# Gated recurrence of a two-block transformer: decays from split log gates, level masks as predicated copies

## The edit

The log gates `LF` are split once per layer into two fp32r parts, `LFh` (over the place of `kN`) and `LFl` (over that of `LF`), and the spans are copied to fp32r. The decays are then two fp32r matmuls per bank in place of one fp32 matmul. The masked product and the sum over levels go; eight predicated copies, each waiting for the one before, write the wanted entries of each tile from PSUM into `scs`: 64 columns in each of the seven levels (the right halves of the level's blocks) and 128 for the diagonal. The part of `scs` above the diagonal was set to zero once. The state's update comes behind the second copy, and the scores of the next unit wait for all eight.

```diff
-        lmask = sc.take(1024)
+        levels = sc.take(1024).bitcast(mybir.dt.int32)
...
-        AM = sc.take(1024)
+        spanR = at("spanR", M + sc.at, [P, 1024], F32R)
+        sc.take(1024)
...
+        def dve_decay_parts(eng):
+
+            eng.wait_ge(suf_ready, 3)
+            eng.wait_ge(kd_ready, 3)
+            eng.wait_ge(k_back, 4)
+            for b in range(NT):
+                eng.tensor_copy(LFh[:, b, :], LF[:, b, :]).then_inc(lf_parts, 1)
+            for b in range(NT):
+                eng.wait_ge(lf_parts, b + 1)
+                eng.tensor_tensor(LFl[:, b, :], LF[:, b, :], LFh[:, b, :], ALU.subtract).then_inc(lf_parts, 1)
+            eng.wait_ge(span_in, 16)
+            eng.tensor_copy(spanR[:, :], span).then_inc(lf_parts, 1)
+        A_MASKS = 8
...
+                else:
+                    eng.wait_ge(lf_parts, 2 * NT + 1)
                 for half in range(2):
-                    mm = eng.matmul(bank[half][:, :], LF[:, b, h * P:(h + 1) * P],
-                                    span[:, half * 512:half * 512 + 512], start=True, stop=True)
+                    over = spanR[:, half * 512:half * 512 + 512]
+                    eng.matmul(bank[half][:, :], LFh[:, b, h * P:(h + 1) * P], over, start=True, stop=False)
+                    mm = eng.matmul(bank[half][:, :], LFl[:, b, h * P:(h + 1) * P], over, start=False, stop=True)
...
-                    eng.wait_ge(a_mask, 2 * u)
+                    eng.wait_ge(a_mask, 8 * u)
...
-                    if u:
-                        eng.wait_ge(a_sum, u)
-                    for half in range(2):
-                        eng.tensor_tensor(AM[:, half * 512:half * 512 + 512], bank[2 + half][:, :],
-                                          lmask[:, half * 512:half * 512 + 512], ALU.mult).then_inc(a_mask, 1)
-                    if b < NT - 1:
-                        (state's update)
-                    eng.wait_ge(a_mask, 2 * u + 2)
                     if u >= 2:
                         eng.wait_ge(ho_ready, u - 1)
-                    eng.tensor_reduce(scs[:, u % 2, :], AM.rearrange("p (l s) -> p s l", l=8), AX_X,
-                                      ALU.add).then_inc(a_sum, 1)
+                    for l in range(8):
+                        at = (l % 4) * P
+                        of, mine, into = (bank[2 + l // 4][:, at:at + P], levels[:, l * P:(l + 1) * P], scs[:, u % 2, :])
+                        if l < LEVELS:
+                            of, mine, into = (v.rearrange("p (n t h) -> p n t h", t=2, h=P // 2 >> l)[:, :, 1, :]
+                                              for v in (of, mine, into))
+                        if l:
+                            eng.wait_ge(a_mask, 8 * u + l)
+                        eng.copy_predicated(into, mine, of).then_inc(a_mask, 1)
+                        if l == 1 and b < NT - 1:
+                            (state's update)
...
                     dve_hgrn_keys(dve)
+                    dve_decay_parts(dve)
                     dve_proj_N(dve, n_in2 + 14, (1, 3, 4, 5), HV)
```

More of the change, by code:

```diff
@@ L202, in build @@
         kd_ready = sem("kd_ready")
+        lf_parts = sem("lf_parts")
         dec_ready = sem("dec_ready")
@@ L208, in build @@
         a_mask = sem("a_mask")
-        a_sum = sem("a_sum")
         u_ready = sem("u_ready")
@@ L1393, in build @@
         valid = sc.take(1)
+        sc.at = -(-sc.at // 8) * 8
         both_at = sc.at
@@ L1607, in build @@
         HU = HG * NT
-        A_MASKS = 2
+        LFh = at("LFh", M + both_at, [P, NT, 512], F32R)
+        LFl = at("LFl", M + forget_at, [P, NT, 512], F32R)
+        def dve_decay_parts(eng):
[10 more added lines that the diff above has]
+        A_MASKS = 8
         def pe_hgrn(eng):
@@ L1657, in output @@
                 h, b = divmod(u, NT)
-                eng.wait_ge(a_sum, u + 1)
+                eng.wait_ge(a_mask, 8 * u + 8)
                 if b == 0 and h >= 2:
@@ L1746, in queries @@
                 eng.tensor_tensor(QI[:, u % 4, :], E[:, u % 2, LEVELS * P:8 * P], q, ALU.mult).then_inc(q_dec, 1)
+            eng.memset(scs[:, :, :], 0.0).then_inc(c_zero, 1)
             queries(0)
+            eng.wait_ge(c_zero, 1)
             for u in range(HU + 1):
@@ L1774, in dve_hgrn @@
-                    eng.wait_ge(a_mask, 2 * u + 2)
                     if u >= 2:
                         eng.wait_ge(ho_ready, u - 1)
-                    eng.tensor_reduce(scs[:, u % 2, :], AM.rearrange("p (l s) -> p s l", l=8), AX_X,
-                                      ALU.add).then_inc(a_sum, 1)
+                    for l in range(8):
[8 more added lines that the diff above has]
+                        if l == 1 and b < NT - 1:
+                            n = 3 * h + b
+                            eng.wait_ge(u_ready, n + 1)
+                            if n >= 4:
+                                eng.wait_ge(ho_ready, (n - 4) // 3 * NT + (n - 4) % 3 + 2)
+                            if b == 0:
+                                eng.tensor_copy(ST[:, n % 4, :], bank[7][:, 0:P]).then_inc(st_ready, 1)
+                            else:
+                                eng.wait_ge(st_ready, n)
+                                eng.scalar_tensor_tensor(ST[:, n % 4, :], ST[:, (n - 1) % 4, :],
+                                                         E[:, u % 2, 1023:1024], bank[7][:, 0:P],
+                                                         ALU.mult, ALU.add).then_inc(st_ready, 1)
@@ L1985, in dve_nsa @@
             eng.memset(pslot_c[:, :, :, :], 0.0).then_inc(c_zero, 1)
-            eng.wait_ge(c_zero, 1)
+            eng.wait_ge(c_zero, 2)
             def post(u):
```

## The computation

```python
logf = jnp.logaddexp(jnp.log(lb), jnp.log1p(-lb) + jax.nn.log_sigmoid(f_logit.astype(f32)))
k = -jnp.expm1(logf)
bc = jnp.cumsum(to_chunks(logf), axis=3)
def step(state, xs):
    qb, kb, vb, bb = xs
    rel = bb[:, :, :, None, :] - bb[:, :, None, :, :]
    decay = jnp.exp(jnp.where(causal[:, :, None], rel, -jnp.inf))
    scores = jnp.einsum('bhtd,bhsd,bhtsd->bhts', qb, kb, decay)
    o_intra = jnp.einsum('bhts,bhsv->bhtv', scores, vb)
    o_inter = jnp.einsum('bhtd,bhdv->bhtv', qb * jnp.exp(bb), state)
    b_last = bb[:, :, -1:, :]
    k_dec = kb * jnp.exp(b_last - bb)
    new_state = state * jnp.exp(b_last[:, :, 0, :, None]) + jnp.einsum('bhsd,bhsv->bhdv', k_dec, vb)
    return new_state, o_intra + o_inter
```

## Where the time went without the edit

| | |
|---|---|
| time, median of 3 | 3714.95 us (3713.42 to 3717.61) |
| the profiled execution | 3713.38 us, span 3711.6 us, mean granted TensorE clock 0.978 |
| TensorE (PE) busy | 3515.2 us, 95% |
| VectorE (DVE) busy | 1640.3 us, 44% |
| ScalarE (ACT) busy | 1249.8 us, 34% |
| GpSimd (POOL) busy | 1444.4 us, 39% |
| decays, L1620 (both layers) | 128 matmul records, median 592 ns; an fp32 matmul leaves two records |

### Its profile

One profiled execution on the slowest core, in us unless ns is written; L12 is line 12 of the kernel. 1 busy time (PEld: TensorE's weight loads), 2 busy tenths in 40 slices (PEclk: granted clock), 3 DMA queues, 4 the chain that ended last, 5 costly groups with the idle time before them and its releaser, 6 DMA issues. The chain is left out here.

```text
span 3711.6 us, 45111 instructions
## 1 busy us (share of the span) xinstructions
PE 3515.2 (95%) x16148; PEld 2758.6 (74%) x16148; DVE 1640.3 (44%) x2556; ACT 1249.8 (34%) x2114; POOL 1444.4 (39%) x615
## 2 busy tenths in 40 slices
PE   7999899899989998998999999899999899989998
PEld 5888666688868887766888777666888677668886
DVE  4442344644244423355443346854331439643312
ACT  3222346422232223365222342453222342632222
POOL 3444322344434443322444434413445245124443
PEclk9999999999999999999999999999999999999999
DMA  4223311123222333211222231102222220112222
GB/s 149 96 95 99 106 63 40 65 94 101 94 73 96 98 98 109 74 46 48 94 96 96 85 116 58 46 27 76 96 95 98 104 75 29 41 52 96 98 95 89
DMA packets 86352, 307.10 MB, mean 83 GB/s; under 512 B 11173, under 2 KB 11813, under 8 KB 84942
## 3 DMA queue, kind: packets, MB, share of 16 engines
q1 hardware_dynamic: 86222, 305.38, 24.8%
HBM read 301.13 MB, written 4.21 MB: 82 GB/s over the span
## 5 line engine op out<-in xcount | busy, mean ns | idle before, releaser
L298 POOL TENSOR_TENSOR wL<-ring,wH 128x1024 fp32r<-128x1024 f32 (+1 forms) x536 | 1308.3, 2441 | 1976.8 <-ACT wH L290 1976.8
L254 PE MATMUL bank<-hH,wH 128*128 128x512 f32 x2624 | 1048.6, 400 | 87.2 <-DVE hL L383 44.6
L255 PE MATMUL bank<-hL,wH 128*128 128x512 f32 x2624 | 1033.6, 394 | 0.0
L256 PE MATMUL bank<-hH,wL 128*128 128x512 f32 x2624 | 1033.3, 394 | 0.0
L290 ACT ACTIVATE wH<-ring 128x1024 fp32r<-128x1024 f32 (+1 forms) x536 | 563.6, 1052 | 1208.7 <-PE bank L256 1030.4
L254 PEld LDWEIGHTS bank<-hH,wH 128*128 128x128 f32 x2624 | 501.0, 191 | 213.9 <-issue 68.5
L256 PEld LDWEIGHTS bank<-hH,wL 128*128 128x128 f32 x2624 | 499.9, 191 | 106.7
L255 PEld LDWEIGHTS bank<-hL,wH 128*128 128x128 f32 x2624 | 501.2, 191 | 103.1 <-issue 1.4
L254 PE MATMUL bank<-guH,wH 128*128 128x512 f32 x1248 | 490.1, 393 | 2.3 <-ACT early L1091 1.4
L256 PE MATMUL bank<-guH,wL 128*128 128x512 f32 x1248 | 486.2, 390 | 0.0
L255 PE MATMUL bank<-guL,wH 128*128 128x512 f32 x1056 | 410.8, 389 | 0.0
(11 more groups left out here) (243 smaller groups left out, 3652.8 us busy)
## 6 DMA issues: line engine op xcount, KB each, us to landing
ring<-in_w SPq DMA_DIRECT2D x376, 512.0 KB, 3.3
ring<-in_down SPq DMA_DIRECT2D x96, 448.0 KB, 3.1
ring<-in_down SPq DMA_DIRECT2D x48, 512.0 KB, 3.3
ring<-in_next SPq DMA_DIRECT2D x16, 512.0 KB, 3.3
mix<-in_table SPq DMA_DIRECT2D x2, 2560.0 KB
mix<-bias SPq DMA_DIRECT2D x4, 768.0 KB, 5.6
ring<-in_vg SPq DMA_DIRECT2D x8, 280.0 KB, 2.8
xT<-in_xT SPq DMA_DIRECT2D x4, 512.0 KB, 6.8
```

Source lines behind the costliest of these rows:

```text
L254: eng.matmul(out, a, hi, start=first, stop=False)
L255: eng.matmul(out, a, lo, start=False, stop=False)
L256: return eng.matmul(out, b, hi, start=False, stop=last)
L298: eng.tensor_tensor(l[:, 0:width], ring[:, n % NSLOT, 0:width], h[:, 0:width], ALU.subtract).then_inc(w_lo, 1)
```

## Measured

The kernel now needs 0.54% more time.

The changed kernel takes 3737.18 us (median of 5, 3734.27 to 3739.07) where the kernel before took 3715.05 us beside it: slower by 22 us, ratio 1.0054, 95% interval 1.0039 to 1.0069. The forecast was 3687 us, range 3670 to 3708.

What follows compares the result with a forecast made beforehand. TensorE was taken to bound the first 12 units of a layer and VectorE the last four. From 3715 us, 23 for the decays and 8 for the tail came off and 3 for the gate split was added: 3687 us, range 3670 to 3708.

Steps and rivals of the forecast that it cites:

- Step 1: TensorE's decays in units with a projection half: 1.88 us becomes 0.92, 23 us less over 24 units if VectorE keeps up.
- Step 2: VectorE's masks and sum, 3.3 us a unit, give way to eight copies of 2.2 us: 1.1 us gained a unit.
- the sentence on the way to a slower kernel: Copies of 0.5 us, or waiting for GpSimd's keys, make VectorE the bound in all units: about 3725 us; slower, chance 0.09.
- Step 3: Eight tail units of both layers, without projection half, VectorE the bound: about 1 us gained each, 8 us in all.
- Step 4: Gate split and span copy ahead of the recurrence, nine VectorE instructions, perhaps 12 us a layer, mostly hidden: 3 us lost.

## Afterwards

### Why the prediction was wrong

**The main cause.** TensorE may write the scores of the next unit only when VectorE has freed the score banks, and VectorE frees them at the end of a chain: TensorE's decays, ScalarE's exponential, two query products on VectorE, then the masks. In the kernel before, this release came 6.4 us after the scores of the unit before had begun, 0.5 us ahead of TensorE, in four of the middle units. In one of the same units of the changed kernel it came after 8.65 us, though TensorE's own work of a unit had become 0.8 us shorter. Before, two masked products freed the banks in 1.28 us, and a long sum followed off the chain; after, all eight copies with the state's update among them, 2.38 us, stand ahead of the release. The other 1.2 us came with the shorter decays (with them alone the release came after 7.5 us): the exponential now stood behind a weight split on ScalarE, and the two query products ran longer beside GpSimd. TensorE's waits for the release rose from 6.4 to 19.2 us a layer, and the 11 middle units of a layer from 76.5 to 83.3 us. Shown by two runs: with only the 128-column query product QI moved behind the copies, all work kept, the changed kernel took 3704.57 us in place of 3737.18, and the 11 units 71.2; with four of the eight copies left out it took 3715.62 us, and the 11 units 74.9. The middle units and the tail, where the release came late, hold 17.0 of the 26.5 us that the two recurrences lost; the other 9.4 us lie at their start and are told below.

**Step 1, "the decays lose 0.96 us of TensorE in each of 24 filled units, 23 us, if VectorE keeps up": the condition failed.** The decays did shrink, to four records 0.23 us apart. But a TensorE busy for all of 73 us in the middle of the recurrence did not mean that only its own work counted: the release of the banks was 0.5 us ahead of it. With the new decays alone and the old masks the kernel took 3725.75 us, 10 us slower than before, and 11 units gained 0.9 us of the 8.7 us of work that they had lost; the release came 7.5 us after the scores of the unit before had begun, and not 6.4. I compared sums of busy time; what had to be compared was how long the chain from one unit's decays to the next scores takes, with what it has to spare. The size was off as well. The 1.88 us of four old decay records run to the end of the last record, while the scores began after 1.71 us; against 0.92 us a unit loses 0.79 us of TensorE, 19 us in 24 units and not 23.

**Step 2, "VectorE gains 1.1 us a unit": right in size, wrong in worth.** Eight copies and their waits took 2.0 to 2.3 us (2.2 forecast), and VectorE's busy time in those 73 us fell from 66.97 to 53.58. But what they replaced was two pieces of different kind: 1.28 us ahead of the release and 1.94 us behind it. The gain came from the piece that nobody waited for, and the piece that TensorE waits for grew. With the copies alone the kernel took 3728.48 us, 13 us slower. I had this in the sentence on the way to a slower kernel (the next scores wait for the last copy), but tied it to copies of 0.5 us; it came at 0.25 us each.

**What the forecast lacked: GpSimd in the chain.** QI, the 128-column query product, takes 0.28 us alone and 2.2 us when GpSimd is making keys (median 2.16 us in the changed kernel), and stood ahead of the release. The copies, whose data come from PSUM, ran in 0.25 us beside GpSimd. The same move of QI in the kernel before gave 3715.56 us, no difference: that delay had cost nothing while the release came in time.

**What it lacked too: idle time, and a lower clock behind it.** With shorter decays TensorE stood idle for 4.48 us ahead of the first scores, and then ran at 0.50 of its clock: 3.36 us for records that take 1.72. With 14 unused matmuls a layer in that gap (3.4 us in the first) the first layer's scores took 1.83 us and the kernel 3729.67 us, 7.5 us less. From first decays to third the two layers gained 2.9 and 1.4 us; another 2.6 us each went at the end of the stage, where the last scores took 1.80 us in place of 3.32. Of the 4.8 us that the start lost in the first layer, 2.9 are therefore the clock. The other 1.9 us are VectorE: the first scores began 8.0 us behind the first decays and not 6.2, as a small instruction ahead of the first query product took 1.52 us beside GpSimd's keys, where it had taken 0.23 us. The loss at the start is there with the new decays alone too (14.1 us for 11.0 from first decays to third).

**Step 3, the tail: 8 us of gain forecast, a loss measured.** The two steps between units without a projection half went from 12.2 to 13.9 us a layer, for the same reason as above: there the scores waited 4.50 us for the last copy, 2.21 us for the masked product before.

**Step 4, 3 us for the split of the gates: too much.** The nine instructions took 4.5 us in the first layer (12 were estimated), and the first decays started 1.4 us earlier than before, as the work ahead of them had; nothing of them is seen.

**Waiting and clock in the middle units.** Without waits the 11 units of the first layer would take 76.5 - 8.7 = 67.8 us by these numbers; they took 83.3. Of the 15.5 us between, 10.6 are idle time of TensorE ahead of the scores. The rest of 4.9 us lies mostly behind two waits, of 2.49 and 2.44 us, where the scores took 2.38 and 2.57 us and the unit lost 1.9 us beyond the wait; behind a wait of 2.43 us it lost 0.2.

**What stays open.** No run moved the weight split on ScalarE or GpSimd's keys, so their share of the late release is read from the timelines only. Which waits bring the lower clock is not settled: the scores ran at full pace behind waits of 2.43 and 3.04 us, and at half of it behind 1.54 us, in the second layer with QI moved, where the clock had fallen at the decays before. Both halves together cost 22 us, and 10 and 13 us each alone; that they add up was measured, not derived.

### What to carry to other kernels

When two engines work in a loop, follow one turn of it from release to release before counting busy time: a change that shortens an engine's work can still lengthen what stands ahead of its signal. Replace a short operation ahead of a release and a long one behind it only by something that is shorter ahead of it, and put behind the signal whatever the waiting engine does not need; here one 128-column product in the wrong place turned 11 us of gain into 22 us of loss. Behind an engine that is busy all the time there can be a chain through other engines with only 0.5 us to spare; then hardly any of the work taken off that engine is won, here 0.9 of 8.7 us.

### What the hardware showed that was not expected

- A VectorE product of 128 columns with both inputs in SBUF took 2.21 us where a GpSimd product ran, and 0.28 us where none did; predicated copies of 64 columns with data in PSUM and the mask in SBUF took the same time with GpSimd at work as without (six in a row, the last of them on 128 columns, 1.74 to 1.78 us either way).
- A predicated copy of 64 columns took 246 ns and one of 128 columns 302 ns: half the columns save a fifth. Eight of them, 576 columns in all, took 2.28 us in a row; the two masked products over 1024 columns took 1.28 us.
- 28 matmuls whose result is thrown away made the kernel 7.5 us faster: in the first layer the granted clock was 0.50 behind the 4.48 us of idle time, and 1.00 with the gap filled to 1.32 us.
